# One ring of four PSUM banks in the mixer of a two-layer decoder, with the key turns and the weight requests moved

**Profiler page.** How to read it: one execution, slowest core, us unless ns; L and a number is a source line. 1 busy time by engine, 2 the same in 40 slices (tenths; PEclk the granted TensorE clock), 3 DMA queues, 4 the chain that set the end, 5 groups by cost and what they waited for, 6 DMA issues and landing times.

```text
span 1795.6 us, 27782 instructions; the slowest of 8 cores (1782.1 to 1795.6 us)
## 1 busy us (share of the span) xinstructions
PE 1622.6 (90%) x10088; PEld 933.9 (52%) x10212; DVE 906.5 (50%) x1444; ACT 753.8 (42%) x1697; POOL 479.1 (27%) x420
## 2 busy tenths in 40 slices
PE   3888899989799999999988879998969999999995
PEld 2666666654344544544466656666424445445442
DVE  1477667765242212217767766776624422122458
ACT  2454455553333243343255665555423332432431
POOL 3233233330100010007863432223201100100266
PEclk8999999999899999999989999999989999999998
DMA  9823412286823006036523230114594130320012
GB/s 148 196 39 49 93 42 48 54 147 87 169 68 71 24 27 115 13 61 115 101 53 60 48 50 18 25 24 83 89 183 99 38 75 22 73 60 13 16 79 105
DMA packets 96609, 129.22 MB, mean 72 GB/s; under 512 B 57696, under 2 KB 62176, under 8 KB 96480
## 3 DMA queue, kind: packets, MB, share of 16 engines
q0 software_dynamic: 26816, 74.46, 25.0%
q1 hardware_dynamic: 69664, 52.99, 11.0%
HBM read 143.81 MB, written 31.33 MB: 98 GB/s over the span
## 4 chain that ended last, share of the span: by engine, by line
PE 66%; ACT 8%; DMA 7%; POOL 7%; DVE 7%; issue 6%; ACTq 0%; DVEq 0%; POOLq 0%; SPq 0%
PE ps L584 25%; PE ps L612 22%; PE ps L348 8%; PE ps L492 7%; DMA arena<-xb 4%; DMA arena<-w_in 2%; POOL arena L1193 2%; POOL arena L1213 2%; POOL arena L1188 2%; PE ps L412 1%; DMA arena<-sh 1%; DVE arena L1103 1%; PE ps L414 1%; ACT arena L779 1%; POOL arena L1204 1%
## 5 line engine op out<-in xcount | busy, mean ns | idle before, releaser
L584 PE MATMUL ps<-arena 128*128 128x512 bf16 (+1 forms) x2560 | 486.2, 350 | 30.2 <-DMA arena<-xb 24.6
L612 PE MATMUL ps<-arena 128*128 128x512 bf16 x2104 | 468.3, 380 | 4.1 <-issue 0.4
L348 PE MATMUL ps<-arena 128*128 128x256 bf16 (+1 forms) x3456 | 390.8, 271 | 39.1 <-DMA arena<-w_in 33.3
L847 ACT ACTIVATE ps<-ps 128x512 f32<-128x512 f32 (+1 forms) x320 | 166.3, 520 | 518.5 <-PE ps L584 518.3
L584 PEld LDWEIGHTS ps<-arena 128*128 128x128 bf16 x2560 | 232.0, 99 | 279.5 <-issue 40.0
L348 PEld LDWEIGHTS ps<-arena 128*128 128x128 bf16 x3456 | 323.8, 100 | 90.8 <-issue 44.2
L612 PEld LDWEIGHTS ps<-arena 128*128 128x128 bf16 x2176 | 212.1, 98 | 250.2 <-issue 2.9
L1103 DVE TENSOR_TENSOR arena<-ps,arena 128x512 f32<-128x512 f32 x272 | 185.7, 688 | 250.7 <-PE ps L612 250.7
L492 PE MATMUL ps<-arena 128*128 128x512 bf16 x512 | 130.4, 412 | 56.4 <-ACT arena L714 51.0
L849 ACT ACTIVATE arena<-ps 128x512 bf16<-128x512 f32 (+1 forms) x320 | 170.9, 534 | 10.0
L1327 POOL TENSOR_TENSOR arena<-arena 128x512 f32<-128x512 f32 x32 | 34.6, 1080 | 526.0 <-DVE arena L1088 526.0
(11 more groups left out here) (116 smaller groups left out, 1624.0 us busy)
## 6 DMA issues: line engine op xcount, KB each, us to landing
arena<-w_ff POOLq DMA_DIRECT2D x32, 1024.0 KB, 14.5
arena<-w_in POOLq DMA_DIRECT2D x14, 1024.0 KB, 18.3
xb<-arena POOLq DMA_DIRECT2D x51, 256.0 KB, 3.0
arena<-xp SPq DMA_DIRECT2D x8, 1024.0 KB, 7.8
arena<-sh SPq DMA_DIRECT2D x32, 256.0 KB, 2.7
hs<-arena SPq DMA_DIRECT2D x32, 256.0 KB, 2.1
yp<-arena SPq DMA_DIRECT2D x16, 512.0 KB, 2.7
arena<-xpt POOLq DMA_DIRECT2D x8, 512.0 KB, 7.8
```

The source lines that it names most:

```text
L348: ins = e.matmul(ps_out, lhsT=w[:, dk, cols], rhs=xt[:, dk, 0:n], start=dk == 0, stop=dk == 7)
L584: ins = e.matmul(psum[b][:, 0:n], lhsT=F1[c % 4][:, dk, fc * 128:(fc + 1) * 128], rhs=xt, start=dk == 0, stop=dk == 7)
L612: ins = e.matmul(psum[b][:, 0:512], lhsT=HID[it % 2][:, ci * 4 + fk, j * 128:(j + 1) * 128], rhs=F2[c % 4][:, fk, half * 512:(half + 1) * ...
L847: e.activation(out=h, in_=h, func=AF.Relu)._wait_ge(*p_h.at(l, it, ci, fc)) \
```

**Timings so far.**

| | us |
|---|---|
| median of 3 runs | 1814.21 |
| lowest and highest of the 3 | 1799.49, 1941.48 |
| the profiled execution | 1797.2 |
| its span, slowest of 8 cores (the others from 1782.1) | 1795.6 |

**Computes.**

```
proj = x @ w_in                            # 1024 -> [q | f | i | g | B | C | h], 512 each
log_f = log(lb + (1 - lb) * sigmoid(f));  k = 1 - exp(log_f);  v = i
# per head of 128: S_t = diag(f_t) S_(t-1) + k_t v_t^T,  o_t = S_t^T silu(q_t)
o = o * rsqrt(mean(o*o) + eps) * onorm_g * silu(g)
u = C * h;  y = B * causal_conv3(u)
x = layer_norm(alpha * x + [o | y] @ w_out)
x = layer_norm(alpha * x + relu(x @ w_ff1)**2 @ w_ff2)   # 1024 -> 4096 -> 1024
```

**Change tried.** Four things are changed.

- The two pairs of banks become one ring of four, `ring_b`, for all products of the mixer but the input projections. Since a bank may now come round while the sample outputs are still open in it, the ring skips the bank named in `kept`, from the sample's first output product to its mean square. VectorE clears four banks at the start, not two.
- On TensorE the key turns move from ahead of the second conv product to behind the third, and the first state product moves from ahead of the fourth conv product to behind it and the second pair of B products. ScalarE's key copies move behind its third conv tap.
- VectorE's first state sum moves from behind the taps of the third conv chunk to behind the last conv chunk.
- GpSimd waits for the transposes of the last prompt unit before it asks for weight chunks 1, 2 and 3.

```diff
     def take(self, *key):
         b = self.banks[self.n % len(self.banks)]
         self.n += 1
+        if b == self.kept:
+            b = self.banks[self.n % len(self.banks)]
+            self.n += 1
...
-    ring_b = Ring([4, 5], until, banks, bank_of)
-    ring_c = Ring([6, 7], until, banks, bank_of)
+    ring_b = Ring([4, 5, 6, 7], until, banks, bank_of)
...
         def turn_keys(l, s, j):
-            b = ring_c.take("ktr", l, s, j)
+            b = ring_b.take("ktr", l, s, j)
...
                 b = ring_b.take("o", l, s, 0)
+                ring_b.kept = b
...
-            b = ring_c.take("ms", l, s, j)
+            b = ring_b.take("ms", l, s, j)
+            if s == SAMPLE:
+                ring_b.kept = None
...
-                b = ring_c.take("w", l, s, j, half)
+                b = ring_b.take("w", l, s, j, half)
...
             gate_b(l, k, s, 0)
-            turn_keys(l, s, 0)
-            if s != SAMPLE:
-                turn_keys(l, s, 1)
             gate_c_h(l, k, s, 1)
             old("w", 0)
...
             gate_c_h(l, k, s, 2)
+            turn_keys(l, s, 0)
+            if s != SAMPLE:
+                turn_keys(l, s, 1)
+            gate_c_h(l, k, s, 3)
+            gate_b(l, k, s, 2)
             if s != SAMPLE:
                 state_product(l, s, 0)
-            gate_c_h(l, k, s, 3)
-            gate_b(l, k, s, 2)
             old("w", 1)
...
             conv_tap(l, s, 0)
-            key_rows(l, k, s, 0)
-            if both:
-                key_rows(l, k, s, 1)
             conv_in(l, k, s, 1)
...
             conv_tap(l, s, 2)
+            key_rows(l, k, s, 0)
+            if both:
+                key_rows(l, k, s, 1)
             conv_in(l, k, s, 3)
...
             conv_taps(l, k, s, 2)
-            if both:
-                add_state(l, s, 0)
             conv_u(l, k, s, 3)
             conv_mix(l, k, s, 2)
             conv_taps(l, k, s, 3)
             conv_mix(l, k, s, 3)
+            if both:
+                add_state(l, s, 0)
...
-        e.memset(psum[4][:, 0:512], 0.0)
-        e.memset(psum[5][:, 0:512], 0.0).then_inc(*c_low.next("banks"))
+        for b in (4, 5, 6):
+            e.memset(psum[b][:, 0:512], 0.0)
+        e.memset(psum[7][:, 0:512], 0.0).then_inc(*c_low.next("banks"))
...
             e.wait_ge(*p_w.at(l, LAST, 1, 1))
+
+            e.wait_ge(*d_xt[4].at(l))
             load_f1(l, 1)
```

More of the change, by code:

```diff
@@ L71, in __init__ @@
         self.seen = seen
+        self.kept = None
     def take(self, *key):
```

**After the run.** Faster: a run takes 4.7% less time than it did.

The changed kernel takes **1717.7 us** (median of five runs, lowest 1717.0), the kernel before 1799.5 beside it. The ratio is 0.953 (95% interval 0.948 to 0.958), so it is faster by 4.7%. The ratio and its interval go by the undisturbed runs alone: one run of each kernel, 1941.5 and 1750.9 us, had cores at a lower granted clock and is left out. The forecast was 1725 us in a range of 1698 to 1768. The profiled executions span 1795.6 us before and 1715.9 after, on their slowest cores: 79.7 us.

The account below looks back on a forecast made before the run. TensorE's waits were taken to bound it: 51.0 us for the key copy, 24.6 for transposes. 47 + 7 + 27.5 = 81.5 us off 1797.2 gives 1716; 4 us held back makes 1720, plus 0.3% 1725 us, range 1698 to 1768.

Parts of the forecast that it names:

- Weight requests: End of both mixers: with weights asked for after the last transpose, it lands in 3.9 us and TensorE's stalls go, 27.5 us.
- The wait of the early projection: Regular mixer steps: the projection no longer waits for ScalarE's key copy; 3.0 us per step in layer 0, 3.5 in layer 1.
- Steps: Mixer steps of both layers: 18 and 21 us from six regular steps each, 8 from sample steps and those after; 47 us.
- The sample step: Early projection's second half waits only for VectorE's second output, put 1.5 us earlier; 2.0 us for this step, each layer.
- The end of the mixer: Last outputs no longer wait for the bank under the second state sum; net 3.5 us per layer, 7 us.
- 4 us held back for missed waits: Whole kernel: allowance for waits that the walk through the steps misses, moving 1716 to 1720 us.
- 0.3% added for the median: Whole kernel: added to get from the profiled execution's 1720 us to the median of 1725 us.
- steps keep their length: Rival, mixer steps: waits move to key turns and first state product, periods stay 41.8 and 43.4 us; 1768 us, chance 0.15.
- the wait does nothing: Rival, weight requests: transposes stay slow through other traffic, so the 27.5 us are not had; 1748 us, chance 0.09.
- the clock falls: Rival, mixer steps: short waits from the shared ring lower TensorE's granted clock to 0.80; 1842 us, chance 0.04.
- sign of being wrong: TensorE waiting over 2 us per step at key turns or state product, a step's clock under 0.95, or waiting for w_ff.
- The ring: Mixer: one ring of four puts the early projection behind the two outputs' banks, so the key copy is off its path.

**Why the prediction was right or wrong.**

The four stretches of the traces, from TensorE's timelines, put the 79.7 us in place: the mixer of layer 0 up to its first hidden product 29.0 us (398.51 less 369.54), layer 0's hidden stage 10.6, layer 1's mixer 22.9, its hidden stage 17.2.

*Weight requests, 27.5 us:* right in mechanism and size. The two hidden stages give 27.8 us; alone the wait brought 27.4, and without it 28 were lost. The last transpose took 6.05 us and not 3.9, which the time in hand covered, and TensorE waits for no chunk.

*The wait of the early projection:* the mechanism was right. The key copy is off its path, 0.42 us are left at the state product, and the key turns wait 0.2 to 0.6 us for the residual sums. The periods are shorter by 3.2 us in layer 0 and 3.9 in layer 1 (forecast 3.0 and 3.5), and VectorE's 1.04 and 0.94 us are gone.

*Steps, 47 us:* the sum came near, as two errors met. The mixers gave 51.9 us; less 5.8 at their ends (below), 46 are the steps'. But layer 0's steps gave some 26 in place of 22 (0.8 of it by first weights that landed sooner, which is not the change's doing), and layer 1's some 20 in place of 25. On the mean of the eight cores of the same two executions it is 24 and 21. In layer 1 the step from 898 to 943 us took 44.9 us, and 44.1 before: the wait for the key copy went, but at its front the second value product now stands 2.38 us for a bank that VectorE's forget step (L946) reads, and runs slowly after it, where TensorE had stood 0.83 us:

```profile
904.64 3.52 PE L369 MATMUL ps<-arena 128*128 128x512 bf16 x8 [2.38 <-DVE arena L946]
```

*The sample step, 2.0 us:* the path was wrong. "It now waits only for VectorE's second output, which I put 1.5 us earlier" was the step that failed, on both counts. The projection's first half had a wait of its own, which the prediction left out; in layer 0 before:

```profile
167.20 1.67 PE L492 MATMUL ps<-arena 128*128 128x512 bf16 x7 [2.25 <-ACT arena L770]
```

That was a wait for a bank that ScalarE reads for the mean square. Now the first half stands 2.32 us in layer 0 and 3.59 in layer 1 for its data, the first output multiply, which ScalarE and GpSimd release late; neither ring nor moves could take that. And the second output multiply, which frees the second half's bank, is not earlier: it starts 11.6 us behind the step's first value product (161.07 less 149.49), and 11.2 before (168.88 less 157.66).

The length of this step can't be read from one core. From its values' first matmul to the next step's it took 30.8 to 37.5 us on the eight cores in layer 0 before and 29.3 to 32.3 after, in layer 1 31.0 to 34.3 before and 29.5 to 34.8 after. The clock makes much of that: in layer 1 after, cores 3 and 4 both idled 5.3 us in it, at 0.85 and 1.00 (the first and the second row):

```profile
981.10:1015.69 34.59, 29.33 (x313) 20.41 (x313) 21.35 (x43) 17.10 (x47) 13.13 (x18) 0.85 0.53 75
979.85:1009.37 29.52, 24.18 (x308) 18.52 (x311) 19.13 (x41) 15.79 (x45) 12.45 (x17) 1.00 0.52 69
```

On the mean of the cores this step and the one behind it gave 5.1 us in layer 0 and 3.2 in layer 1, together 8.3 where 8 were forecast. With the path wrong, that is luck. How the gain came about no run shows.

*The end of the mixer, 7 us:* somewhat oversized. From the first output matmul to the projection behind the hidden product it took 16.04 and 16.63 us in the two layers, and 13.25 and 13.49 after: 2.8 and 3.1 us where 3.5 were forecast, 5.8 of the two already ahead of the hidden product. The waits left are 1.5 us, not 1. The slow clock of the hidden product, of which the prediction had counted 1.2 us as gone, stayed (8.4 us in layer 0, 8.65 in layer 1). Against that went a wait of 0.88 us at the mean square, which the prediction had not counted, and most of the slow clock of the last output products. The run that fills the idle moments gained 5.2 us more. That a shorter wait would give the clock back was the unspoken assumption.

*The sum:* 81.5 us in the prediction, 79.7 measured; the 4 us held back for missed waits were two too many. The 0.3% added for the median, 5 us, were not needed either, which leaves the forecast 7 us over the 1717.7 measured.

Of the rivals, "steps keep their length" is refuted by the periods, "the wait does nothing" by the run with that wait alone, "the clock falls" by the granted clock of 1.00 in the regular steps. But the prediction's sign of being wrong, a step under 0.95, did come in layer 1's sample step, with 0.85 on the slowest core, where 0.95 had been granted before; in layer 0's it was 0.95, and 0.86 before.

*The ring* was credited with freeing the early projection. The moves alone do that; the ring's own 9 us lie at four bank waits under the state sums, of which the prediction had seen the two at the mixers' ends.

**What to carry to other kernels.**

When an engine waits for a bank and not for data, look first at who fills and empties that bank last; moving that product behind the others did more here (45 us) than sharing all banks (23), and sharing without moving only put the wait elsewhere. Small-packet transfers that are needed soon should be let through before bulk loads are requested, where the bulk has time to spare. A stall that is shortened isn't a stall removed: its price in clock, which differs from core to core, goes for certain only when other work fills it.

**What the hardware showed.**

The same idle moments cost nothing on one core and much on another. Ahead of the first hidden product TensorE idled 1.3 to 1.9 us on every core of the changed kernel's profiled execution. The product took 7.07 us in three of the sixteen cases (eight cores, two layers) and 8.0 to 9.6 in the others. The wait of 0.42 us in each regular step left the clock at 1.00. And 2 MB of weights ahead of it hold back a transpose, which lands 6 us after its issue without them, to 19 us.
